# Attention stages: another order of the score banks, and TensorE's waits moved or dropped

**Profiler page.** How to read it: one execution, slowest core, us unless ns; L and a number is a source line. 1 busy time by engine, 2 the same in 40 slices (tenths; PEclk the granted TensorE clock), 3 DMA queues, 4 the chain that set the end, 5 groups by cost and what they waited for, 6 DMA issues and landing times.

```text
span 3432.2 us, 44159 instructions
## 1 busy us (share of the span) xinstructions
PE 3379.9 (98%) x15792; PEld 2785.6 (81%) x15792; DVE 2015.7 (59%) x3202; ACT 1436.9 (42%) x2515; POOL 1579.8 (46%) x829
## 2 busy tenths in 40 slices
PE   9999999999999999999999999999999999999998
PEld 8877887888888778878888887888888887888887
DVE  5775666112367656751223675769865676759953
ACT  3256743332333567442323456333333447333332
POOL 3447454444434574544443642445543641435543
PEclk9999999999999999999999999999999999999999
DMA  4311123222332111322343221532344221532322
GB/s 173 110 57 44 38 88 115 98 98 98 109 108 99 50 44 46 112 102 98 115 142 118 69 87 60 180 123 105 134 140 138 69 87 56 184 120 100 134 98 99
DMA packets 96890, 346.65 MB, mean 101 GB/s; under 512 B 12640, under 2 KB 13408, under 8 KB 96096
## 3 DMA queue, kind: packets, MB, share of 16 engines
q1 hardware_dynamic: 96736, 344.62, 28.9%
HBM read 338.15 MB, written 6.29 MB: 100 GB/s over the span
## 4 chain that ended last, share of the span: by engine, by line
PE 85%; DVE 8%; ACT 5%; issue 2%; ACTq 0%; DVEq 0%
PE ps L392 43%; PE ps L817 15%; PE ps L1426 4%; PE ps L550 4%; ACT arena L1299 3%; PE ps L403 3%; DVE split L1270 2%; PE ps L1709 2%; PE ps L1206 1%; PE ps L789 1%; PE ps L1919 1%; DVE ps L1262 1%; PE ps L805 1%; PE ps L1229 1%; PE ps L461 1%
## 5 line engine op out<-in xcount | busy, mean ns | idle before, releaser
L315 POOL TENSOR_TENSOR weights_lo<-arena,weights_hi 128x1024 fp32r<-128x1024 f32 x462 | 1169.4, 2532 | 1450.0 <-ACT weights_hi L285 1349.0
L285 ACT ACTIVATE weights_hi<-arena 128x1024 fp32r<-128x1024 f32 x490 | 516.8, 1055 | 609.0 <-PE ps L817 354.9
L392 PE MATMUL ps<-moving_hi,weights_hi 128*128 128x512 f32 x2144 | 536.3, 392 | 3.3 <-ACTq L278 1.8
L392 PE MATMUL ps<-moving_lo,weights_hi 128*128 128x512 f32 x2144 | 531.2, 390 | 0.0
L392 PE MATMUL ps<-moving_hi,weights_lo 128*128 128x512 f32 x2144 | 530.0, 389 | 0.0
L392 PEld LDWEIGHTS ps<-moving_hi,weights_hi 128*128 128x128 f32 x2144 | 399.8, 188 | 89.8 <-ACT weights_hi L285 4.0
L392 PEld LDWEIGHTS ps<-moving_hi,weights_lo 128*128 128x128 f32 x2144 | 402.2, 188 | 82.9
L392 PEld LDWEIGHTS ps<-moving_lo,weights_hi 128*128 128x128 f32 x2144 | 401.1, 188 | 83.8 <-issue 1.0
L336 DVE TENSOR_TENSOR moving_lo<-arena,moving_hi 128x512 fp32r<-128x512 f32 x196 | 204.5, 1094 | 224.0 <-ACT moving_hi L331 223.9
L534 POOL TENSOR_TENSOR weights_lo<-arena,weights_hi 128x512 fp32r<-128x512 f32 x80 | 104.9, 1321 | 274.2 <-ACT weights_hi L285 193.4
L1299 ACT ACTIVATE arena<-ps,arena 128x512 f32<-128x512 f32 (+1 forms) x320 | 165.9, 525 | 121.7 <-DVE arena L1262 121.5
(11 more groups left out here) (396 smaller groups left out, 5436.6 us busy)
## 6 DMA issues: line engine op xcount, KB each, us to landing
arena<-wstream SPq DMA_DIRECT2D x532, 512.0 KB, 3.3
arena<-modw SPq DMA_DIRECT2D x64, 512.0 KB, 3.9
arena<-modw_first SPq DMA_DIRECT2D x32, 512.0 KB, 4.1
layer_input<-arena SPq DMA_DIRECT2D x2, 2048.0 KB, 10.2
arena<-layer_input SPq DMA_DIRECT2D x2, 2048.0 KB, 8.1
arena<-xT SPq DMA_DIRECT2D x4, 512.0 KB, 5.6
outT<-arena SPq DMA_DIRECT2D x8, 256.0 KB, 2.1
arena<-con SPq DMA_DIRECT2D x1, 1285.0 KB, 10.5
```

What stands on the lines that cost most here:

```text
L285: m.nc.scalar.activation(m.w_hi[:, (base + j) % 2, :], slab(m, base + at), ACT.Copy).then_inc(hi_ready, 1)
L315: m.nc.gpsimd.tensor_tensor(m.w_lo[:, n, :], slab(m, base + (j if at is None else at)), m.w_hi[:, n, :].bitcast(F32), ALU.subtract)\
L392: mm = m.nc.tensor.matmul(bank, unit_tile(w, k), a[:, k, :], start=(p == 0 and k == 0), stop=(p == 2 and k == KD - 1))
```

**Timings so far.**

- time, median of 3 (lowest to highest): 3432.82 us (3428.74 to 3434.47)
- profiled execution, span: 3432.2 us
- TensorE matmul busy: 3379.9 us (98%)
- VectorE busy: 2015.7 us (59%)
- ScalarE busy: 1436.9 us (42%)
- GpSimd busy: 1579.8 us (46%)
- mean granted TensorE clock: 0.990 of full speed
- score matmuls, L1206: 640
- transposes, L1217: 800
- products with the values, L1229: 640

**Task.**

```python
s = jnp.einsum('bqhd,bkhd->bhqk', qb, k) * scale
p = masked_softmax(s, mask)          # exp(s - rowmax), 0 where masked; sum over the row
o = jnp.einsum('bhqk,bkhd->bqhd', p, v)
```

**Modification.** In the four stages with 16 units (`wide_last` is true by default, and false only for the latent attention): the bank with the 512-column tile comes last, not first, in the scores, the maxima and the exponentials. TensorE's three waits on `exped` before the banks' scores are gone, except one wait for all three of unit 0 ahead of the scores of unit 1. The wait on `exped` ahead of the transposes is gone, and the third group of the transposes of u waits for all three exponentials of u+1. In all stages: the transposes' waits on `lo_out` are gone, and the value products go through the key tiles in the order 0, 3, 2, 1, with a wait for the first of three parts ahead of tile 0 and for all three ahead of tile 3.

```diff
+SCORE_BANKS_WIDE_LAST = ((1, ((0, 0), (2, 128))), (2, ((1, 0),)), (0, ((3, 0),)))
...
+    score_banks = SCORE_BANKS_WIDE_LAST if wide_last else SCORE_BANKS
...
-                for g, (bank, parts) in enumerate(SCORE_BANKS):
-                    if u:
+                if wide_last and u == 1:
+                    pe.wait_ge(exped, 3)
+                for g, (bank, parts) in enumerate(score_banks):
+                    if u and not wide_last:
                         pe.wait_ge(exped, 3 * (u - 1) + g + 1)
-                    elif begun.banks:
+                    elif not u and begun.banks:
                         pe.wait_ge(*begun.banks(bank))
...
             def turn(u):
-                pe.wait_ge(exped, 3 * u + 3)
+                if not wide_last:
+                    pe.wait_ge(exped, 3 * u + 3)
                 for g, (bank, parts) in enumerate(PT_BANKS):
-                    if u:
-                        pe.wait_ge(lo_out, 3 * u - 2 + g)
+                    if wide_last and g == 2 and u + 1 < NU:
+                        pe.wait_ge(exped, 3 * (u + 1) + 3)
...
                 for p, (part, ready) in enumerate(((pt, hi_out), (low, lo_out))):
-                    pe.wait_ge(ready, 3 * u + 3)
-                    for kt in range(TT):
+                    for kt in (0, 3, 2, 1):
+                        if kt in (0, 3):
+                            pe.wait_ge(ready, 3 * u + (1 if kt == 0 else 3))
                         mm = nc.tensor.matmul(m.ps[:, 6, kt * P:T], values(j, b, kt),
                                               m.r(part)[:, PT_AT[kt]:PT_AT[kt] + T - kt * P],
-                                              start=(p == 0 and kt == 0), stop=(p == 1 and kt == TT - 1))
+                                              start=(p == 0 and kt == 0), stop=(p == 1 and kt == 1))
...
-                for g, (bank, parts) in enumerate(SCORE_BANKS):     # rowmax on VectorE, exps on ScalarE
+                for g, (bank, parts) in enumerate(score_banks):
```

More of the change, by code:

```diff
@@ L1158, in stacked_keys, with attention_stage @@
             in_turn(pool, cut, m.nc.gpsimd.tensor_tensor(m.r(low)[n:n + 64, :], rows, m.r(high)[half:half + 64, :].bitcast(F32), ALU.subtract))
-def attention_stage(m, nb, terms, values, masks, causal, out, totals, column, gates=(), base=0, taps=None, late=None, heads=NH, begun=Begun()):
+def attention_stage(m, nb, terms, values, masks, causal, out, totals, column, gates=(), base=0, taps=None, late=None, heads=NH, begun=Begun(),
+                    wide_last=True):
     nc = m.nc
@@ L2759, in first_layer @@
                     after(m.causal_wide), m.causal_wide, lambda b, pair: m.o_mla[:, pair, :], m.totals, lambda j, b: 2 * NH + j, gates=gates[3:5], base=C1["gate"] + 3,
-                    taps=TAPS_FRONT, begun=normed)
+                    taps=TAPS_FRONT, begun=normed, wide_last=False)
     compressed = compressed_attention_stage(m, gates[5:9], C1["gate"] + 5, latent)
```

**After the run.** The edit hardly moved the run time (+0.34%).

| | before | changed |
|---|---|---|
| median, 8 runs each | 3432.86 us | 3443.45 us |
| lowest to highest | 3428.16 to 3436.42 us | 3439.26 to 3451.97 us |
| ratio, 95% interval | | 1.0034 [1.0024, 1.0044] |
| profiled span | 3432.2 us | 3444.8 us |
| TensorE matmul busy | 3379.9 us | 3390.4 us |

The changed kernel is slower by 0.34%, some 11 us. The last line of the table is worked out from the timelines: for each of the four stages with 16 units, the time from its first score matmul to the first gate product behind it, in order 99.41, 99.42, 103.39, 103.14 us before and 101.69, 102.33, 105.14, 105.12 us after.

A forecast was written before the change was run, and what follows sets the result against it. The prediction took a ring of ScalarE and VectorE to set most units' period, though TensorE is busy nearly all the time. Its terms, +7, +5, -3 and perhaps -1 us, gave +8 us: 3440.5 us, between 3424 and 3449.

The forecast's parts named there:

- The ring: Middle units of the stages: ScalarE and VectorE wait only for each other, 5.83 us a unit, TensorE having no step in it.
- The rival: Ring-set units: ScalarE and VectorE only follow TensorE; 0.25 us saved in 64 units, -11 us, 3422 us; faster by over 0.2%: 0.2.
- The order's price: First bank's maxima, 128 and 384 columns instead of 512: 0.15 us a unit in some 46 units, +7 us.
- The start: Start of each of four stages: unit 1's scores wait for all three banks, +1.2 us each, +5 us.
- The late units: Late eight units of the second block's stages: TensorE sets the pace, 0.2 us saved in each of 16, -3 us.
- The sum: All terms of the forecast together: +8 us, giving 3440.5 us.
- The fourth term: Stages' ends: the split waits of the value products save perhaps 1 us more.

**Why the prediction was right, and where it was off.**

The main cause of the slowdown: in most units of these attention stages TensorE isn't what sets the period, and the change lengthened what does, a ring of ScalarE and VectorE (5.83 us a unit before, 5.92 us after). The change also delayed each stage's start. The wait for all three exponentials of unit 0 ahead of unit 1's scores costs 6.2 us: with those waits put back bank by bank the four stages take 408.07 us, with the whole change 414.28 us. The new order of the banks costs 4.0 us: with those waits put back, the stages take 408.07 us in the new order and 404.07 us in the old one (with the joined wait kept, 414.28 and 410.71 us, a difference of 3.6 us). The new order of the value products, with their waits, gives 1.3 us back (405.36 us without it, 404.07 us with it). Together 6.2 + 4.0 - 1.3 = 8.9 us, which is what the stages grew by. These prices are differences of one trace of each kernel. In whole times only the start's is clear of noise (3440.42 us with the joined wait and 3435.82 us without it, in the old order); the order's is carried by the ring's 0.09 us a unit, which shows between both traces in the new order and both in the old one.

**The ring.** The prediction read a unit's 5.83 us as a ring of ScalarE and VectorE without TensorE in it. That was right. The chain of waits passes only through those two, before and after. With one link of 0.6 us left out of the ring (ScalarE's copy of half of a unit's output), the period fell from 5.83 to 5.57 us, and TensorE was the whole chain. TensorE's slack there was larger than "hardly any": 0.26 us. The rival, that the ring only follows TensorE, also falls by the order alone: put back to 512 columns first, with TensorE's waits still changed, the period went from 5.92 to 5.83 us.

**The order's price.** I put +0.15 us on a unit, +7 us in all, from the length of the first bank's maxima, 0.76 against 0.61 us. Measured: +0.09 us in each of some 40 units that the ring sets; with a first exponential that comes 0.23 us later in each stage (1.85 us after the stage's first score matmul, 1.62 us before) it makes 4.0 us in all. The right direction and too large a term. From the start of the maxima to the first exponential it was 0.84 us (366.51 to 367.35) and is 0.96 us (362.30 to 363.26), not 0.99; and the exponentials with their read-outs take 2.18 us up to the copy behind them (363.26 to 365.44), where they took 2.21 us (361.52 to 363.73).

**The start.** I put +1.2 us on each of the four stages, +5 us, and it measured 6.2 us. In the first stage the intervals of the first two units grew by 1.21 us together (8.89 to 10.10 us), as forecast; 0.08 us of it belongs to the new order (8.97 us with the waits bank by bank). In the other three they grew by 1.86 to 1.89 us. There TensorE's granted clock fell after its 2.62 to 2.66 us of idleness, which made some 0.66 us more in each, 2 us in all; that part I hadn't foreseen, and the section on the hardware below shows it.

**The late units: the step that missed.** The prediction took 3 us off for 16 late units of the second block, "an estimated 0.2 us in each", because ScalarE waits for the transposes there and TensorE sets the pace. TensorE does set the pace: the chain of waits there is its own from end to end. But the period is 6.35 to 6.39 us with the change, 6.38 us without it, and 6.38 us with only the waits ahead of scores and transposes changed. The 0.2 us came from no row, and it wasn't there. The starts in the trace moved within the unit (from the first score to the first value product 1.97 us before, 1.76 us after; from there to the gate product 1.42 us before, 1.68 us after), and the sum stayed. With the value products put back, and the other waits still dropped or moved, they are 1.98 and 1.41 us again: the waits ahead of the scores gave no part of the shift. Where the ring was taken out, in units with cheaper scores (1.28 us in the chain, 2.16 us in the late units), the whole change gave 0.08 us a unit, under half of the 0.2 us I had put on the late units.

**The sum.** The terms added up to +8 us (the time given with them, 3440.5 us, is 7.7 us over 3432.82 us), and 8.9 us were found inside the stages. That they lie so close is in part luck. The order was 3 us too dear, the late units' 3 us didn't come, and the two cancel; the start was 1.2 us too cheap. The fourth term held: I put 1 us on the stages' ends for the value products' split waits, and from the last unit's first exponential to the gate product behind the stage it is 0.20 to 0.24 us less with them in each stage, 0.9 us of the 1.3 us they give.

The time moved by 10.6 us in the medians, 8.2 to 15.1 us by the interval, so the rest of about 2 us outside the four stages isn't clear of noise, and its cause is open. Executions of one kernel differ by more than that, and with the clock: of the kernel before, one took 3425.74 us at a mean granted clock of 0.994 and one 3437.61 us at 0.988. Between the second and the third of the four stages, the five profiled kernels with the changed value products or waits (and with the ring whole) took 677.4 to 679.4 us, where the kernel before took 675.7 us; there they show a wait for GpSimd's low parts of a weight matrix of 0.5 to 1.1 us that the kernel before doesn't have. Behind the fourth stage it is the other way: 526.5 to 528.8 us, and 530.3 us in the kernel before. No run was made to isolate either.

**On reading the page.** What makes this case hard to read is TensorE's 98%. The Trainium skill, in "Perfetto Trace Analysis", section "Identifying the Most-Contended Engine", warns that matmul busy share isn't a good measure of how close one is to TensorE's limit, and sends the reader to the arithmetic done as a share of the peak and to the share of its weight loads. The trace agrees with the warning: from 361 to 373 us TensorE was "busy" 11.92 of 12 us, although it could do a unit in 5.57 us where it was given 5.83. But its weight loads, 10.30 of these 12 us, also stood above ScalarE's 9.70 and VectorE's 8.41 us; only the chain of waits showed that those two set the pace.

**What to carry to other kernels.**

Before making the busiest engine's instruction stream smoother, follow the chain of waits through one steady unit: an engine that is busy nearly all the time (98% here) may have no step in it. In a chain that goes round between two other engines, what counts is how much work the first of them must do before the second can start, so a wide tile alone can be a better first bank than two narrower ones (0.84 us against 0.96 us here, to the first exponential). Look at a stage's start separately: joining three waits into one there, where the pipeline is still empty, cost more in this kernel (6.2 us) than the longer ring did in all its units.

**What the runs showed of the hardware.**

The longer stall at a stage's start cost more than the idle time that it added. In the second changed stage TensorE waited 2.62 us for the exponentials, from about 1253.2 to 1255.85 us. The stretches behind that, in the changed kernel (stretch, length, TensorE busy us and matmuls, granted clock, DMA share, GB/s):

```profile
1253.00:1255.80 2.80, 0.23 (x1) 1.00 0.62 190
1255.80:1257.00 1.20, 1.15 (x6) 0.72 0.00 0
1257.00:1258.00 1.00, 1.00 (x5) 0.50 0.00 0
1258.00:1259.00 1.00, 1.00 (x4) 0.50 0.00 0
1259.00:1261.00 2.00, 2.00 (x11) 0.81 0.00 0
1261.00:1263.00 2.00, 2.00 (x17) 1.00 0.00 0
```

The granted clock fell to 0.50 (1.2 of 2.4 GHz) after the stall, when TensorE was already at work again, and came back some 3 us later. The stall added about 1.4 us of idle time, and this stage's first two intervals grew by 1.86 us. The second interval between units' first exponentials was 6.58, 6.78 and 6.77 us in the three stages where this happened, and 6.11 us in the first stage, where the same idle time of 2.62 us left the clock at 1.00. With unit 1's waits put back bank by bank the idle time was 1.50 to 1.53 us and this interval 6.11 us in all four.

Over all profiled kernels, 12 of these starts had an idle time of 2.42 to 2.66 us, and in 9 of them the clock fell to 0.50, in some of them before TensorE was at work again; 20 had one of 1.02 to 1.53 us, and in none of them did it fall. Which of the 12 it spares isn't explained by the runs. The Trainium skill, in "TensorE: Matmul & The Clock Gate", Part 1, says that the clock is gated by how busy the engine has been recently and has these two levels; the trace agrees with both levels, 1.00 and 0.50.

The second thing is how little TensorE gained by fewer waits. In the late units, where the chain is TensorE's alone, dropping or moving its waits ahead of scores and transposes left the period at 6.38 us. The four stages stayed at 405.36 us as well, but most of their units are set by the ring and would hide such a gain.
